# Router of a mixture-of-experts layer: filler products in the gaps, tokens stationary for its last blocks, first gather in two banks

**Trace summary.** One profiled execution on the slowest core, in us unless ns is written; L12 is line 12 of the kernel. 1 busy time (PEld: TensorE's weight loads), 2 busy tenths in 40 slices (PEclk: granted clock), 3 DMA queues, 4 the chain that ended last, 5 costly groups with the idle time before them and its releaser, 6 DMA issues.

```text
span 884.7 us, 11248 instructions
## 1 busy us (share of the span) xinstructions
PE 851.1 (96%) x4138; PEld 527.8 (60%) x4138; DVE 362.3 (41%) x610; ACT 278.6 (31%) x420; POOL 45.6 (5%) x46
## 2 busy tenths in 40 slices
PE   6999999999999999998999999999999999999993
PEld 4788888888888888876435344353543534434331
DVE  6364664556466466654202231322313223132126
ACT  6564454564464455452004111011110111101104
POOL 1102130012002001000000000000000000000002
PEclk9999999999999999997999999999999999999997
DMA  9986556557455587757699999999999999999993
GB/s 337 384 292 188 197 177 224 160 172 237 144 167 188 180 320 272 297 191 286 246 424 390 389 422 420 418 421 419 421 422 418 423 422 417 422 421 421 421 419 130
DMA packets 67792, 281.28 MB, mean 318 GB/s; under 512 B 4752, under 2 KB 4912, under 8 KB 45104
## 3 DMA queue, kind: packets, MB, share of 16 engines
q1 hardware_dynamic: 66544, 276.63, 80.5%
q0 software_dynamic: 1216, 4.24, 1.6%
HBM read 278.70 MB, written 2.14 MB: 317 GB/s over the span
## 4 chain that ended last, share of the span: by engine, by line
PE 86%; DMA 7%; SPq 3%; DVE 2%; issue 1%; ACT 1%; DVEq 0%; ACTq 0%
PE bank L1484 22%; PE bank L1183 13%; PE bank L1185 13%; PE bank L1184 13%; PE bank L1516 10%; PE bank L1450 6%; DMA extra<-in_w_up 3%; DMA ring<-in_w_down 3%; SPq L421 2%; PE bank L1418 2%; PE bank L1419 1%; PE bank L1232 1%; SPq L428 1%; PE bank L1264 1%; PE bank L1241 1%
## 5 line engine op out<-in xcount | busy, mean ns | idle before, releaser
L788 DVE TENSOR_TENSOR w_lo<-ring,w_hi 128x1024 fp32r<-128x1024 f32 x128 | 163.9, 1286 | 117.3 <-ACT w_hi L516 116.9
L516 ACT ACTIVATE w_hi<-ring 128x1024 fp32r<-128x1024 f32 x128 | 133.6, 1058 | 116.7 <-PE bank L1185 106.1
L1183 PE MATMUL bank<-w_hi,hT_hi 128*128 128x512 f32 x384 | 153.1, 399 | 5.2 <-DVE w_lo L788 5.2
L1185 PE MATMUL bank<-w_hi,hT_lo 128*128 128x512 f32 x384 | 150.3, 391 | 0.0
L1184 PE MATMUL bank<-w_lo,hT_hi 128*128 128x512 f32 x384 | 149.9, 390 | 0.0
L1484 PE MATMUL bank<-ring,xeT 128*64 128x512 f32 x384 | 86.5, 597 | 0.6 <-DMA ring<-in_w_up 0.6
L1183 PEld LDWEIGHTS bank<-w_hi,hT_hi 128*128 128x128 f32 x384 | 72.5, 189 | 21.1 <-issue 6.9
L1185 PEld LDWEIGHTS bank<-w_hi,hT_lo 128*128 128x128 f32 x384 | 72.4, 188 | 15.6
L1184 PEld LDWEIGHTS bank<-w_lo,hT_hi 128*128 128x128 f32 x384 | 72.6, 189 | 14.5
L1450 PEld LDWEIGHTS bank<-pickD,x 128*128 128x128 f32 x496 | 57.1, 192 | 18.7 <-issue 18.7
L1094 DVE TENSOR_TENSOR y_sum<-y_sum,bank 128x512 f32<-128x512 f32 x56 | 36.6, 684 | 77.3 <-PE bank L1419 76.9
(11 more groups left out here) (197 smaller groups left out, 822.0 us busy)
## 6 DMA issues: line engine op xcount, KB each, us to landing
ring<-in_w_in SPq DMA_DIRECT2D x47, 1024.0 KB, 5.2
ring<-in_w_gate SPq DMA_DIRECT2D x26, 1024.0 KB, 18.2
ring<-in_w_up SPq DMA_DIRECT2D x22, 1024.0 KB, 22.6
extra<-in_w_up SPq DMA_DIRECT2D x20, 1024.0 KB, 17.7
ring<-in_w_out SPq DMA_DIRECT2D x16, 1024.0 KB, 5.2
early_a<-in_w_gate SPq DMA_DIRECT2D x16, 1024.0 KB, 17.4
early_a<-in_w_up SPq DMA_DIRECT2D x16, 1024.0 KB, 24.3
ring<-in_w_down SPq DMA_DIRECT2D x16, 1024.0 KB, 22.6
```

The source lines that it names most:

```text
L516: nc.scalar.activation(w_hi[:, n % SPLITS, :], ring[:, at, cols], ACT.Copy).then_inc(halves_hi, 1)
L788: ins = nc.vector.tensor_tensor(w_lo[:, n % SPLITS, :], ring[:, at, cols], w_hi[:, n % SPLITS, :].bitcast(F32), ALU.subtract)
L1183: nc.tensor.matmul(dst, hi, rhs_of(rhs[0]), start=first, stop=False)
L1185: return nc.tensor.matmul(dst, lo, rhs_of(rhs[0]), start=False, stop=last)
```

**Timings so far.**

| what | before |
|---|---|
| median of 3 runs | 885.48 us (883.74 to 888.35) |
| profiled execution, its own time | 886.49 us |
| profiled execution, span of the core | 884.7 us |
| TensorE (PE) matmul busy | 851.1 us (96%) |
| VectorE (DVE) busy | 362.3 us (41%) |
| ScalarE (ACT) busy | 278.6 us (31%) |
| mean granted TensorE clock | 0.988 of full |
| read from HBM | 278.70 MB, 317 GB/s over the span |

**Task.**

```python
def reference(x, ...):
    h = rmsnorm(x, attn_norm_g)
    proj = h @ w_in                        # q, k, v of two groups of 8 heads, and 8 forget logits
    fo = rmsnorm(fox_attention(...), fox_out_norm_g)
    mo = rmsnorm(moba_attention(...), moba_out_norm_g)
    x = x + concatenate([fo, mo]) @ w_out
    x = x + hier_moe(rmsnorm(x, ffn_norm_g), ...)
    return rmsnorm(x, final_norm_g)

def hier_moe(h, ...):                      # t: 256 tokens x 2048
    g_logits = t @ w_group_router + b_group_router              # 4 groups
    group = argmax(g_logits); p_top_group = softmax(g_logits)[group]
    e_logits = (t @ w_expert_router + b_expert_router)[group]   # 4 experts of that group
    top_p, top_i = top_k(softmax(e_logits), 2); top_p = top_p / sum(top_p)
    combine = one_hot(group) * within(top_i, top_p) * p_top_group
    hid = silu(einsum('td,edf->tef', t, w_gate)) * einsum('td,edf->tef', t, w_up)
    return einsum('tef,efd->td', hid * combine[:, :, None], w_down)
```

**Modification.** The router's columns of the chunks 12 to 15 of x (the last block) are no longer multiplied in four row groups. The partial sums of chunks 0 to 11 are copied and added into bank 5 inside the last slot of the output projection; then `route_last` accumulates the last four chunks onto them with the transposed tokens as the stationary operand, once for each half of the tokens. The products that nobody reads now write bank 4; there is one of 512 columns ahead of the last transposes, one of 256 behind them, three of 512 (two before) behind the router, and one of 64 (384 before) behind the counts. The first gather fills two banks of 256 columns in place of one of 512, each with its own semaphore and its own move to xeT. On VectorE, two small operations of the reciprocal square root become one for each column, and the copy of the partial sums comes earlier. The load of the twentieth slot (over the memory of newT) waits for the router's last product.

```diff
@@ -261,6 +261,7 @@
         first_half_in = sem("first_half_in")
         parts_ready = sem("parts_ready")
         parts_moved = sem("parts_moved")
+        first_part_full, first_part_moved = sem("first_part_full"), sem("first_part_moved")
         first_loaded, small_loaded = sem("first_loaded"), sem("small_loaded")
         slot_in = [sem(f"slot_in{s}") for s in range(RING)]
         halves_hi, halves_split = sem("halves_hi"), sem("halves_split")
@@ -319,6 +320,7 @@
         OUT_ORDER = [(kind, cb, 2 * kind + j) for kind in range(2) for cb in range(4) for j in range(2)]
         GATHER_BANKS = (6, 7, 4, 5)
         SCATTER_BANKS = (4, 5, 6, 7)
+        FIRST_BANKS = (6, 5)
         LAST_BANKS = (0, 1, 6, 7, 2, 3, 4, 5)
         LAST_ORDER = [(half, cb) for half in range(HALF) for cb in range(4)]
         GAINED_FIRST = [(half, cb) for half in range(HALF) for cb in range(2)]
@@ -459,7 +461,7 @@
                     elif first and j < MOE_RING + ONCE:
                         sp.wait_ge(halves_used, N_HALVES)
                         if j == MOE_RING + ONCE - 1:
-                            sp.wait_ge(parts_ready, 1)
+                            sp.wait_ge(routed_pe, 1)
                     elif first and j < 2 * MOE_RING + ONCE:
                         sp.wait_ge(moe_used, j - ONCE - MOE_RING + 1)
                     else:
@@ -775,8 +777,10 @@
                 dve.wait_ge(sd_ready, k)
                 guess, error = r0[:, cols], r1[:, cols]
                 own(nc.vector.reciprocal(guess, sd[:, cols]))
-                own(nc.vector.tensor_tensor(error, guess, guess, ALU.mult))
-                own(nc.vector.tensor_tensor(error, error, ms[:, cols], ALU.mult))
+                for c in range(cols.start, cols.stop):
+                    last = nc.vector.scalar_tensor_tensor(out=r1[:, c:c + 1], in0=r0[:, c:c + 1], scalar=r0[:, c:c + 1],
+                                                          in1=ms[:, c:c + 1], op0=ALU.mult, op1=ALU.mult)
+                own(last)
                 own(nc.vector.tensor_scalar(error, error, -0.5, 1.5, ALU.mult, ALU.add))
                 own(nc.vector.tensor_tensor(rs[:, k - 1 if row is None else row, cols], guess, error, ALU.mult))
 
@@ -956,18 +960,20 @@
                                       tokens_of(bank[LAST_XT_BANK[h] + 1][:, :])[:, :, h * P:(h + 1) * P]).then_inc(
                                           xt_moved_dve, 1)
 
+            def move_parts():
+                dve.wait_ge(parts_ready, 1)
+                nc.vector.tensor_copy(hid[:, 0:T], bank[4][:, 0:T]).then_inc(parts_moved, 1)
+
             for h in range(HALF):
                 add_out(1, 3, (h,))
+                if h == 0:
+                    move_parts()
                 last_xT(h)
             dve.wait_ge(squares, HALF + 8)
             own(nc.vector.tensor_reduce(ssq[:, 10:12], ssq[:, 2:10].rearrange("p (h c) -> p h c", h=HALF),
                                         AX.X, ALU.add))
 
-            def move_parts():
-                dve.wait_ge(parts_ready, 1)
-                nc.vector.tensor_copy(hid[:, 0:T], bank[4][:, 0:T]).then_inc(parts_moved, 1)
-
-            rsqrt(4, ssq[:, 10:12], D, beside=move_parts)
+            rsqrt(4, ssq[:, 10:12], D)
 
 
 
@@ -1072,14 +1078,22 @@
 
                 base = q * SLOTS_PAIR
                 for c in range(4):
+                    if first and c == 0:
+                        for part, full, moved in ((0, first_part_full, first_part_moved), (1, g_full, g_moved)):
+                            dve.wait_ge(full, 1)
+                            at = slice(2 * part, 2 * part + 2)
+                            nc.vector.tensor_tensor(
+                                xeT[:, at, :], bank[FIRST_BANKS[part]][:, 0:2 * P].rearrange("p (k s) -> p k s", k=2),
+                                gT[:, 2 * KD + 2 * part:2 * KD + 2 * part + 2].unsqueeze(2).to_broadcast([P, 2, P]),
+                                ALU.mult).then_inc(moved, 1)
+                        weights()
+                        continue
                     dve.wait_ge(g_full, 4 * q + c + 1)
                     nc.vector.tensor_tensor(
                         xeT[:, 4 * c:4 * c + 4, :],
                         bank[GATHER_BANKS[c]][:, :].rearrange("p (k s) -> p k s", k=4),
                         gT[:, 2 * KD + 4 * c:2 * KD + 4 * c + 4].unsqueeze(2).to_broadcast([P, 4, P]),
                         ALU.mult).then_inc(g_moved, 1)
-                    if first and c == 0:
-                        weights()
                 dve.wait_ge(wt_full, FREE + q)
                 pick(pickW, i, pickW_ready)
                 dve.wait_ge(wt_full, FREE + q + 1)
@@ -1205,11 +1219,12 @@
                                            start=k < first + 4, stop=k > last - 4)
                 return ins
 
-            def add_quarters(dst, parts, n):
+            def add_quarters(dst, parts, n, stop=True):
 
                 for half in range(HALF):
                     ins = nc.tensor.matmul(dst[:, half * QUAD:half * QUAD + n], parts[:, half * P:(half + 1) * P],
-                                           of("add4")[:, 0:n], start=True, stop=True)
+                                           of("add4")[:, 0:n], start=stop or half == 0, stop=stop,
+                                           skip_group_check=not stop)
                 return ins
 
             pe.wait_ge(first_loaded, 16)
@@ -1331,11 +1346,11 @@
                 pe.wait_ge(xt_moved_act, cb + 1 + cb // 3)
                 pe.wait_ge(xt_moved_dve, cb + 1 + cb // 3)
                 pe.wait_ge(wsmall_ready, 2)
-                return narrow_product(bank[4], newT, wr, NG + NE, range(4 * cb, 4 * cb + 4), 0, KD - 1)
+                return narrow_product(bank[4], newT, wr, NG + NE, range(4 * cb, 4 * cb + 4), 0, KD - 5)
 
             def keep_busy(n):
 
-                nc.tensor.matmul(bank[3][:, 0:n], ident, small[:, 0:n], start=True, stop=True)
+                nc.tensor.matmul(bank[4][:, 0:n], ident, small[:, 0:n], start=True, stop=True)
 
             def last_slot(dst):
 
@@ -1351,10 +1366,12 @@
                                                                                kk * 512:(kk + 1) * 512],
                                                  False, k == KD - 1)
                         if half == 1 and part == 0:
+                            pe.wait_ge(parts_moved, 1)
+                            add_quarters(bank[5], hid, NG + NE, stop=False)
                             new_xT(3, (0,))
                     if half == 0:
                         last.then_inc(last_half_full, 1)
-                        route(2)
+                        route(2).then_inc(parts_ready, 1)
                 last.then_inc(halves_used, 2)
 
             for i, (kind, cb, j) in enumerate(OUT_ORDER):
@@ -1392,11 +1409,23 @@
                     route((i - 12) // 2)
                 if i == 14:
                     new_xT(2)
+            def route_last(half):
+
+                pe.wait_ge(xt_moved_act, 4 + half)
+                pe.wait_ge(xt_moved_dve, 4 + half)
+                n = NG + NE
+                for k in range(KD - 4, KD):
+                    last = nc.tensor.matmul(bank[5][:, half * QUAD:half * QUAD + n], newT[:, k, half * P:(half + 1) * P],
+                                            wr[:, k * n:(k + 1) * n], start=False, stop=k == KD - 1,
+                                            skip_group_check=True)
+                return last
+
+            route_last(0)
+            keep_busy(512)
             new_xT(3, (1,))
-            route(3).then_inc(parts_ready, 1)
-            pe.wait_ge(parts_moved, 1)
-            add_quarters(bank[5], hid, NG + NE).then_inc(routed_pe, 1)
-            for _ in range(2):
+            keep_busy(256)
+            route_last(1).then_inc(routed_pe, 1)
+            for _ in range(3):
                 keep_busy(512)
 
             pe.wait_ge(small_dve, 7)
@@ -1409,7 +1438,7 @@
             for half in range(HALF):
                 last = nc.tensor.matmul(bank[2][:, 0:NE], ones, mask[:, half, :], start=half == 0, stop=half == 1)
             last.then_inc(routed_pe, 1)
-            keep_busy(384)
+            keep_busy(64)
 
 
             def scatter(dst, half, cb, u=1):
@@ -1432,11 +1461,14 @@
 
                     for half in range(HALF):
                         pe.wait_ge((pickD_half, pickD_ready)[half], 1)
-                        for k in range(4):
-                            last = nc.tensor.matmul(bank[GATHER_BANKS[0]][:, k * P:(k + 1) * P],
-                                                    x_rows(half, k), pickD[:, half, :], start=(half == 0 and k == 0),
-                                                    stop=(half == HALF - 1 and k == 3), skip_group_check=True)
-                    last.then_inc(g_full, 1)
+                        for part, full in enumerate((first_part_full, g_full)):
+                            for k in range(2):
```

(10 more changed lines are left out.)

**After the run.** The kernel needs nearly the same time, 0.19% less.

| | before | after |
|---|---|---|
| median (22 runs each) | 884.27 us | 882.84 us |
| lowest to highest | 883.13 to 888.35 us | 881.22 to 884.73 us |
| ratio after to before | | 0.9981 (95% interval 0.9974 to 0.9989) |
| profiled execution, its own time | 886.49 us | 882.62 us |
| profiled execution, span | 884.7 us | 880.8 us |

The change makes the kernel 0.19% faster, 1.4 us by the medians. The two traces differ by more, 3.9 us. The traced execution of before is one of its slowest (886.49 us where the median of 22 is 884.27), so the pair of traces shows more than the change brings.

A forecast was written before the change was run, and what follows sets the result against it. Loads were taken to bound the kernel behind the routing, with DMA full from 440 us. Gains of 2.6 us (masks to gather), 1.2 (gather) and about 0.75 (two banks), together 4.5 us, gave 881.0 us, range 878.8 to 884.6.

The forecast's parts named there:

- the low clock: In the routing, TensorE is granted 0.50 (1.2 GHz) from 410 us on, after standing idle between 405.5 and 409.1 us.
- mark to the masks' start: Until the masks, no gain: sums leave the tail, about 0.5 us enters the last slot, a filler delays transposes about 0.6 us.
- masks' start to the gather: Between masks and gather, 4.0 us before (412.70 to 416.69) becomes about 1.3 us, 2.6 us gained.
- gather to the first expert product: First gather and its move: 1.95 us forecast gain, from the gather at full speed (1.2) and two banks (0.75).
- the two banks: In the first gather's move, two banks save about 0.75 us.
- the hole in the loads behind the routing: DMA idle 416.5 to 425.6 us until first expert products free slots; bringing those forward should come off the end one for one.
- filling TensorE's idle stretches: In the routing, filling the three idle stretches between 405.5 and 409.1 us should keep the clock at 2.4 GHz.
- the gather at full speed: In the first gather, 16 instructions take 1.9 us against 3.07 us, so 1.2 us gained.

**Why the prediction was right in direction and wrong in size.**

The main cause of the measured outcome, 1.4 us in place of 4.5: the low clock that the change removes costs a typical execution of the kernel before little. It was 3.4 us long in a traced execution near the median, and 10.2 us in the one trace that the prediction read. With the unread products that hold the clock added to the kernel before, and nothing else of the change, it took 883.86 us, not to be told from the 884.00 us without them. With the whole change the first expert product comes 0.94 us earlier than in that typical execution.

The kernel before was traced twice. The start of the third block's router product is a mark that all traces have. It stands here in the first trace of before, the second trace of before and the trace after:

```profile
401.42 0.64 PE L1204 MATMUL bank<-heads_rows,small 128*32 128x256 f32 x8
```

```profile
402.18 0.64 PE L1204 MATMUL bank<-heads_rows,small 128*32 128x256 f32 x8
```

```profile
402.05 0.64 PE L1218 MATMUL bank<-heads_rows,small 128*32 128x256 f32 x8
```

From there, with the gather's start taken from the chain of waits:

| stretch | forecast gain | before, first trace | before, second trace | after | gain against first / second |
|---|---|---|---|---|---|
| mark to the masks' start | 0 us | 11.09 us | 10.78 us | 11.00 us | 0.09 / -0.22 us |
| masks' start to the gather | 2.6 us | 4.18 us | 2.52 us | 1.71 us | 2.47 / 0.81 us |
| gather to the first expert product | 1.95 us | 3.84 us | 2.57 us | 2.22 us | 1.62 / 0.35 us |
| sum | 4.5 us | 19.11 us | 15.87 us | 14.93 us | 4.18 / 0.94 us |

Of the 0.94 us, 0.5 comes with the clock: the kernel before with the unread products alone needs 15.40 us for the whole stretch. The shorter last unread product and the two banks bring 0.7 us together, and 0.2 us is lost up to the masks. These shares are differences of single traces, and the medians are too coarse to confirm each of them.

- That the hole in the loads behind the routing makes the end was right. Four more unread products ahead of the first gather moved the first expert product by 3.1 us, and the time by 3.1 us. The hole itself was read a little wide, as 416.5 to 425.6 us: the loads run at full pace until 417 us and start again at 425.1 us.
- That filling TensorE's idle stretches keeps its clock at 2.4 GHz was right: in all 22 timed executions the mean granted clock was 0.993 to 0.995, and without the two unread products around the last transposes the trace shows it fall to 0.50 again at 410.5 us. The Trainium skill, "TensorE: Matmul & The Clock Gate", Part 1, names the same two levels, 1.2 and 2.4 GHz, and says that the point where matmuls at a kernel's start become fast varies from run to run, by about 500 ns. The traces agree that it varies, here in the middle of a kernel and by more: the same program had the clock low from 409.0 to 419.2 us in one execution and from 410.5 to 414.0 us in another.
- The stages were sized well for the execution that was read: 4.5 us forecast, 4.18 us in the pair of traces, 3.9 us in the spans. From the end of the masks to the gather 4.0 us became 1.5 us, where 1.3 had been forecast.
- The step that failed is that the low clock, 0.50 "from 410 us on", was taken as what every execution pays. Of 61 executions of before, 7 had a mean clock near that of the first trace (0.987 to 0.989), with a median of 887.11 us; 30 had 0.991 or 0.992, as in the second trace, with 883.85 us. In the second trace the gather ran at full speed already (1.80 us). So the 2.6 us forecast between the masks and the gather were 0.81 us, and the 1.2 us forecast for the gather at full speed were nothing.
- The two banks of the first gather were put at 0.75 us; with the gather back in one bank the stretch from gather to first expert product was 0.6 us longer.
- The predicted 881.0 us lies 1.8 us below the measured 882.84 us, and part of that nearness is luck. The forecast started from 885.48 us, the median of the first three runs; over 22 runs the median of before is 884.27 us. From there the forecast gain of 4.5 us, three times the measured one, would have led to 879.8 us, 3.1 us too low.

The 1.4 us of the medians and the 0.94 us between typical traces agree as well as runs that spread by 3.5 us or more can. Executions of before with the long loss are gone as well: none of the 22 after is over 884.73 us, where before had up to 888.35. A difference of means counts them in: 884.65 against 883.05 us, 1.6 us.

The clock is not the whole of it. The other 24 of the 61 executions of before had a mean clock as high as the changed kernel's (0.993 to 0.995), and their median is 884.60 us, 1.8 us above the changed kernel's.

The part of the change that puts the router's last block on stationary tokens was not run by itself. Up to the masks the whole change loses 0.22 us against the second trace of before: the masks start 11.00 us after the mark in place of 10.78. Without the two unread products around the last transposes they start at 10.66 us, so those products cost about 0.3 us there and the rest, the router on stationary tokens with the earlier addition (0.35 us inside the last slot), gains about 0.1 us. VectorE's chain of squares, root and logits ends last in that stretch.

Why executions of one clock still spread (after: 881.22 to 884.73 us at 0.993 to 0.995) stays open. Part of it lies outside the routing: in the seven traces, of six kernels, the mark stands between 401.4 and 402.5 us, and from the first expert product to the end of the span it takes 463.8 to 465.3 us, each a spread about as large as what the change gained.

**What to carry to other kernels.**

A drop of the granted clock that one trace shows may be longer or shorter in the next execution of the same program. Before a gain is worked out from it, compare the traced execution's time and mean clock with those of the other runs: here the trace stood 2.2 us above the median, and it was not the execution that the median rewards. A cure for such a drop can take away the slow tail and leave the middle nearly where it was. Where loads wait for the first use of a full buffer, as here, time on the path to that first use comes off the end nearly one for one, and one deliberate delay shows it cheaply.

**What the runs showed of the hardware.**

The same instructions, with the same idle stretches within some tenths of a microsecond (1.2, 0.6 and 0.5 us between 405.5 and 409.1 us in one trace, between 406.3 and 409.8 us in the other), were followed by 10.2 us at half clock in one execution and 3.4 us in another, and 10 of 61 executions had a mean clock of 0.995, as high as any of the changed kernel. In every trace the clock is also low in the last 10.7 to 11.7 us of the span, after TensorE's last product, so a mean clock of 0.993 to 0.995 does not by itself mean a loss in the middle.
